# The first six in-projection tiles without the shift of h, the shift units behind them, x loaded first

## The chip, the cores and the metric

The kernel runs on the 8 cores of one Trainium2 chip, each with the same program and its own slice of the tokens; nothing is exchanged between cores. A time is the device time of the slowest core in microseconds (us). Engines are named as in the profile: PE (TensorE), with PEld for its weight loads, DVE (VectorE), ACT (ScalarE), POOL (GpSimd), SP (SyncE, which issues the transfers).

## What is computed

One layer of a streaming encoder, for 2048 prompt tokens and 8 running streams of 16 tokens. Cut to the part that the change touches:

```python
mod = jax.nn.silu(c) @ w_ada + b_ada
sh1, sc1, gt1, sh2, sc2, gt2 = jnp.split(mod, 6, axis=-1)
h = rms_norm(x, g_pre_mix) * (1 + sc1) + sh1
q, k, v, glu_a, glu_b, gate_att, gate_conv = jnp.split(h @ w_in, IN_SPLITS, axis=-1)
glu = glu_a * jax.nn.sigmoid(glu_b)
dw = causal_dwconv(glu, conv_hist, conv_w, conv_b)     # width 31
```

Behind it come windowed attention on q, k, v, the merge of the two branches, an output projection with a norm and a residual, and a gated MLP with a width-3 convolution. All of that is unchanged.

## The kernel before

Each core holds 256 prompt tokens, 128 tokens of halo ahead of them and 16 tokens of its stream: 400 columns (`XC`), with features on the partitions, so x is `xres`, 8 row tiles (`KD`) of 128 x 400. All large weights come as **units** of 128 x 1024 float32 (0.5 MB), two to a transfer (a pair, 1 MB), in the order that `unit_stream` lists. Four pairs fit in the landing buffer `raw`; SP issues pair n when both low parts of pair n - 4 are made. A unit is split in two: a float16 high part `w_hi` by ACT (L869), and the bfloat16 rest `w_lo` by POOL (L559) or DVE (L1114), as `low_by_vector` says. There are 16 slots for split units; a slot is free when PE has used its unit. A product is three matmuls for each 128 rows: high weight by high and by low h, low weight by high h (`split_product`, L577). h and its low part are made likewise by ACT and DVE.

The units ("ada", 0, k) and ("ada", 1, k) are the weights of the shift and of the scale of the first norm, one unit for each row tile k of h. PE multiplies them with the condition vector, 16 matmuls of 4 columns (`ada_product`, L603); `coefficients` on DVE turns the results into `mod`. The units ("in", n) are 30 tiles of the input projection: 0 to 3 two GLU pairs (gate and value, 304 columns), 4 to 7 q (274 columns), 8 k and 9 v (400 columns), 10 to 13 the other GLU pairs, 14 on the branch gates. `OUTER` = 6 tiles have banks of their own (`FIRST_RING`); tile 6 takes over bank 0, from tile 2, a GLU gate that ACT reads.

The front goes in four groups of two row tiles (`EARLY`). Of each group the four ada units come first, then two in tiles. When a group of h is ready, PE adds its two row tiles to all in tiles that have their weights (`first_tiles`), so the products start with the first rows of h and end soon after the last. For each group DVE makes coefficients, the three steps for the stream's columns (L1259 to L1261), the scaled rows (L1263) and, after ACT's float16 copy with the shift as bias (L909, L913), the low parts (L1269, L1272). Low parts of weights and the relative bias table (`prompt_bias`) stand between them.

Each engine works in the order written for it. ACT in particular goes through high parts up to `unit_ahead(t)` before it reads tile t: through the unit of tile 5 and `FIRST_LEAD` = 5 more for the outer tiles, `LEAD` = 10 ahead for later ones. The reading of a GLU gate is two tanh steps into `th` (L925, L927), of the value a product on DVE (L1288 to L1291). Then DVE does the 31 taps of the convolution in small lots behind each tile (L1305, L1308). Beside tile 10 (`ITEM_TILE`) attention begins (L704): it wants q, k and v read.

At the start SP issues the constants, pair 0, x in two halves, then pairs 1 to 3.

## Time and profile before

| what | value |
|---|---|
| median of 3 runs | 490.96 us (488.67 to 491.11) |
| profiled execution | 489.17 us, span 487.4 us on its slowest core (core 6) |
| spans of the cores | 473.8 to 487.4 us |
| busy on core 6 | PE 83%, DVE 71%, ACT 55%, POOL 51% |
| mean DMA rate | 181 GB/s, 88.23 MB |

All rows are of core 6. Busy time says how full an engine is, not what the others wait for; the chain does: it starts from the last instruction and goes back, at each step to what released it. The idle time in square brackets in a timeline row is what the engine waited before that row, with the releaser. A row of the timeline can merge several like instructions; "x2" is their count. PEclk and the granted clock give TensorE's clock as a share of 2.4 GHz.

### The profile page before, as it was taken

What the parts mean: (1) busy time and instruction counts of PE and PEld (TensorE: products, weight loads), DVE (VectorE), ACT (ScalarE), POOL (GpSimd) and SP (SyncE); (2) the same over time, 40 slices, a digit from 0 to 9 for tenths busy, and PEclk for the clock granted to TensorE, in tenths of its full rate; (3) what the DMA queues carried; (4) which work ended last, traced back from release to release, by engine and by line L of the source; (5) the groups of instructions that cost most, each with busy time, mean ns of one, the idle gap of its engine ahead of it and who ended that gap; (6) DMA issues with size and microseconds to landing.
All of it is one profiled execution on the core that took longest, in us unless ns stands there. A gap on an engine that the chain in (4) does not pass through costs nothing.

```text
span 487.4 us, 9560 instructions; the slowest of 8 cores (473.8 to 487.4 us)
## 1 busy us (share of the span) xinstructions
PE 406.3 (83%) x3773; PEld 323.3 (66%) x3773; DVE 346.4 (71%) x743; ACT 267.0 (55%) x561; POOL 248.7 (51%) x119
## 2 busy tenths in 40 slices
PE   5346398899979969969934769999999997999993
PEld 5234276477757857757834557888888886888773
DVE  2799957867898995884987968867787887222305
ACT  3656539657655644934535635776777677432010
POOL 1356747998672891463457533566566533331001
PEclk9999789999998997997975989999999999998885
DMA  7986783778650881754666106556445654045002
GB/s 226 338 244 237 235 280 99 276 232 274 225 180 21 270 286 50 225 208 173 249 198 258 75 1 210 225 210 221 173 175 173 231 201 174 1 174 121 1 1 91
DMA packets 15197, 88.23 MB, mean 181 GB/s; under 512 B 3216, under 2 KB 4496, under 8 KB 4912
## 3 DMA queue, kind: packets, MB, share of 16 engines
q1 hardware_dynamic: 15008, 87.47, 52.5%
q8 instruction: 30, 0.49, 0.4%
q14 instruction: 15, 0.12, 0.1%
q10 hardware_dynamic: 144, 0.14, 0.1%
HBM read 86.14 MB, written 1.54 MB: 180 GB/s over the span
## 4 chain that ended last, share of the span: by engine, by line
PE 47%; DVE 32%; ACT 9%; issue 6%; DMA 4%; SPq 0%; DVEq 0%; ACTq 0%
PE banks L577 41%; DVE w_lo L1114 7%; DVE banks L1308 4%; ACT w_hi L869 3%; DMA xres<-in_x 3%; DVE banks L1565 3%; DVE h_words L1272 2%; DVE h_words L1507 2%; PE banks L603 2%; DVE banks L1563 2%; DMA raw<-in_w 1%; ACT conv_words L1069 1%; DVE banks L1586 1%; PE banks L704 1%; PE banks L630 1%
## 5 line engine op out<-in xcount | busy, mean ns | idle before, releaser
L559 POOL TENSOR_TENSOR w_lo<-raw,w_hi 128x1024 bf16<-128x1024 f32 x108 | 245.5, 2292 | 197.4 <-ACT w_hi L869 197.3
L577 PE MATMUL banks<-h_words,w_hi 128*128 128x276 f16 (+3 forms) x1184 | 226.8, 294 | 23.3 <-DVE h_words L1272 10.1
L869 ACT ACTIVATE w_hi<-raw 128x1024 f16<-128x1024 f32 x153 | 156.0, 1051 | 43.4 <-DMA raw<-in_w 43.3
L577 PE MATMUL banks<-h_words,w_lo 128*128 128x276 f16 (+3 forms) x592 | 173.7, 293 | 0.0
L577 PEld LDWEIGHTS banks<-h_words,w_hi 128*128 128x128 f16 x1184 | 116.8, 101 | 59.0 <-DVE h_words L1272 11.1
L1114 DVE TENSOR_TENSOR w_lo<-raw,w_hi 128x1024 bf16<-128x1024 f32 x52 | 80.6, 1563 | 8.0 <-ACT w_hi L869 7.7
L577 PEld LDWEIGHTS banks<-h_words,w_lo 128*128 128x128 bf16 x592 | 59.6, 101 | 16.2
L577 PE MATMUL banks<-shared,w_hi 128*128 128x272 f16 x352 | 67.8, 297 | 2.8 <-DVE shared L1545 2.8
L1308 DVE SCALAR_TENSOR_TENSOR banks<-glu,cst,banks 128x304 f32<-128x304 f32 x116 | 53.3, 532 | 0.0
L577 PE MATMUL banks<-shared,w_lo 128*128 128x272 f16 x176 | 52.3, 297 | 0.0
L577 PEld LDWEIGHTS banks<-shared,w_hi 128*128 128x128 f16 x352 | 36.4, 104 | 11.8 <-DVE shared L1545 3.1
L603 PE MATMUL banks<-cond,w_hi 128*128 128x4 f16 x384 | 24.0, 166 | 11.9 <-DVE mod L1156 8.3
L603 PEld LDWEIGHTS banks<-cond,w_hi 128*128 128x128 f16 x384 | 23.0, 100 | 13.5 <-issue 8.8
L577 PE MATMUL banks<-merged_words,w_hi 128*128 128x274 f16 x128 | 25.5, 301 | 4.7 <-DVE merged_words L1453 4.7
L1477 DVE TENSOR_TENSOR banks<-banks,gated 128x274 f32<-128x274 f32 (+1 forms) x15 | 6.6, 442 | 29.9 <-ACT gated L1092 29.9
L1563 DVE TENSOR_SCALAR banks<-conv_words,cst 128x274 f32<-128x274 f32 x22 | 12.4, 566 | 20.0 <-ACT conv_words L1071 20.0
L1079 ACT ACTIVATE conv_words<-banks 128x274 f32<-128x274 f32 x22 | 8.8, 399 | 31.3 <-DVE banks L1565 31.3
L603 PE MATMUL banks<-cond,w_lo 128*128 128x4 f16 x384 | 23.7, 165 | 0.0
L1565 DVE SCALAR_TENSOR_TENSOR banks<-conv_words,cst,banks 128x274 f32<-128x274 f32 x44 | 22.3, 507 | 1.6
L577 PE MATMUL banks<-att,w_hi 128*128 128x274 f16 x128 | 22.9, 280 | 0.5 <-DVE att L1437 0.4
L603 PEld LDWEIGHTS banks<-cond,w_lo 128*128 128x128 bf16 x384 | 21.6, 99 | 0.7
L577 PEld LDWEIGHTS banks<-shared,w_lo 128*128 128x128 bf16 x176 | 18.2, 104 | 4.4
(175 smaller groups left out, 488.1 us busy)
## 6 DMA issues: line engine op xcount, KB each, us to landing
raw<-in_w SPq DMA_DIRECT2D x80, 1024.0 KB, 6.2
xres<-in_x SPq DMA_DIRECT2D x2, 800.0 KB, 12.2
out_y<-xres SPq DMA_DIRECT2D x3, 272.0 KB, 2.2
cst<-in_consts SPq DMA_DIRECT2D x1, 485.0 KB, 4.9
out_y<-xres ACTq DMA_DIRECT2D x1, 136.0 KB, 2.0
out_y<-xres SPq DMA_DIRECT2D x1, 136.0 KB, 2.2
bias_s<-merged_words SPq DMA_DIRECT2D x8, 5.0 KB, 5.7
out_kp<-kk SPq DMA_DIRECT2D x1, 64.0 KB, 6.6
```

Source lines behind the costliest of these rows:

```text
L559: nc.gpsimd.tensor_tensor(w_lo[:, SLOT[u]], raw_unit(u), w_hi[:, SLOT[u]], ALU.subtract)\
L577: ins = pe.matmul(out, a[:, SLOT[u], wk, :], moving[:, xpart, k0 + n, cols], start=start and n == part == 0, stop=stop and n == len(tiles) ...
L603: ins = pe.matmul(out, a[:, SLOT[u], kt, :], cond4[:, kt, :], start=kt == 0 and a is w_hi, stop=kt == KD - 1 and a is w_lo)
L869: act.activation(w_hi[:, SLOT[u]], raw_unit(u), ACT.Copy).then_inc(hi_done, 1)
L1079: act.activation(gelu, gconv, ACT.Gelu_apprx_tanh).then_inc(gelu_ready, 1)
L1114: dve.tensor_tensor(w_lo[:, SLOT[u]], raw_unit(u), w_hi[:, SLOT[u]], ALU.subtract).then_inc(lo_vector, 1)
L1272: dve.scalar_tensor_tensor(out=h[:, 1, k, 0:S0], in0=hx[:, k, 0:S0], scalar=mod[:, 0, k, 0:1], in1=h[:, 0, k, 0:S0], op0=ALU.add, op1=ALU. ...
L1308: ins = dve.scalar_tensor_tensor(out=acc_c if j < TAPS - 1 else dw[:, c, :], in0=src, scalar=tap, in1=acc_c, op0=ALU.mult, op1=ALU.add)
L1477: ins = dve.tensor_tensor(acc[:, 0:n] if k == KD - 1 else total, sq[:, 0, 0:n] if k == 1 else total, sq[:, k, 0:n], ALU.add)
L1507: ins = dve.scalar_tensor_tensor(out=h2[:, 1, k, c], in0=xres[:, k, src], scalar=mod[:, 4, k, stream:stream + 1], in1=h2[:, 0, k, c], op0= ...
L1563: own.link(dve.tensor_scalar(gconv, src, tap, fconv_b[:, i:i + 1], ALU.mult, ALU.add))
L1565: ins = dve.scalar_tensor_tensor(out=gconv, in0=src, scalar=tap, in1=gconv, op0=ALU.mult, op1=ALU.add)
```

## The change

1. **Stream.** All eight scale units come first, then in tiles 0 to 5, then all eight shift units. `low_by_vector` gives DVE the odd ones of both kinds and in tiles 0 and 3.
2. **Tiles 0 to 5** are products of the scaled rows alone, h without its shift (`hs`, a new buffer in the space of `gates`). They run whole, when all eight row tiles are ready, with no slices by groups. The shift's part of a tile is the same for all tokens of a stream: `shift`, in high and low parts, times the tile's weights, two columns (prompt and stream). PE makes these 6 x 24 matmuls after the last shift unit, DVE copies them to `in_bias`, and the readers of tiles 0 to 5 add them.
3. **The shift units' products** stand behind tiles 3, 4 and 5 (`SHIFT_BEHIND`). Only then is h itself made from `hx`, for tile 6 on.
4. **Tile order.** k and v become tiles 4 and 5, q tiles 6 to 9. `FIRST_RING` is (0, 5, 1, 4, 2, 6), so tile 6 takes over bank 0 from tile 0. GROUP = 4: two groups of four row tiles for scale and for shift.
5. **x first.** SP issues both halves of x before pair 0.
6. The first 32 columns of the GLU are masked on ACT (two steps on `th` in place of one), no longer on DVE.

```diff
 def unit_stream():
-    order = []
-    for g in range(EARLY):
-        order += [("ada", part, k) for k in (2 * g, 2 * g + 1) for part in (0, 1)] + MAIN[max(2 * g - 2, 0):2 * g]
-    first, late = 2 * EARLY - 2, 0
+    order = [("ada", 1, k) for k in range(KD)] + MAIN[:OUTER] + [("ada", 0, k) for k in range(KD)]
+    first, late = OUTER, 0
...
+SHIFT_BEHIND = ((), (), (), (0, 1), (2, 3), (4, 5, 6, 7))
...
-            return UNIT[TILES[t]] + LEAD if t >= OUTER else UNIT[TILES[OUTER - 1]] + FIRST_LEAD
+            return UNIT[TILES[t]] + LEAD if t >= OUTER else OUTER_END + 1 + FIRST_LEAD
...
             sp.dma_start(cst[:, :], consts).then_inc(consts_in, 16)
+            for some, arrived in ((slice(0, KD // 2), x_in), (slice(KD // 2, KD), x_rest_in)):
+                sp.dma_start(xres[:, some, :], x[:, some, :]).then_inc(arrived, 16)
...
+            for k in range(KD):
+                ada_product(UNIT["ada", 1, k])
+
+            pe.wait_ge(hs_ready, KD)
+            for t in range(OUTER):
...
+                u, cols = UNIT[TILES[t]], in_columns(t)
+                wait_low(pe, u)
+                split_product(tile_out(t, cols.stop - cols.start), u, range(KD), hs, 0, cols, True, True)\
+                    .then_inc(mm, 1)
+                for k in SHIFT_BEHIND[t]:
+                    ada_product(UNIT["ada", 0, k])
+
+            pe.wait_ge(shift_ready, 2)
+            for t in range(OUTER):
+                at = IN_BIAS_COL + 2 * t
+                ins = split_product(psum[:, IN_BIAS, at:at + 2], UNIT[TILES[t]], range(KD), shift, 0, slice(0, 2),
+                                    True, True)
+            ins.then_inc(in_bias_mm, 1)
...
+            high_parts(UNIT["ada", 0, 5])
+
+            def shifted_high(k):
+                act.activation(h[:, 0, k, 0:S0], hx[:, k, 0:S0], ACT.Identity, bias=mod[:, 0, k, 0:1])
+                act.activation(h[:, 0, k, S0:XC], hx[:, k, S0:XC], ACT.Identity, bias=mod[:, 0, k, 1:2])\
                    .then_inc(h_hi, 1)
...
+            act.wait_ge(shift_ready, 1)
+            for k in range(GROUP):
+                shifted_high(k)
+            high_parts(UNIT["ada", 0, 7])
+            act.wait_ge(shift_ready, 2)
+            for k in range(GROUP, KD):
+                shifted_high(k)
+            high_parts(OUTER_END + 2)
+            act.wait_ge(in_bias_ready, 1)
...
+            scale_rows(0)
+            for k in range(GROUP):
+                scaled_low(k)
+            vector_lows(UNIT["ada", 1, 7])
+            scale_rows(1)
+            for k in (4, 5):
+                scaled_low(k)
+            vector_lows(UNIT["in", 0])
+            for k in (6, 7):
+                scaled_low(k)
+            prompt_bias(1)
+            vector_lows(UNIT["ada", 0, 3])
+            shift_group(0)
+            for k in range(GROUP):
+                shifted_low(k)
+            vector_lows(UNIT["ada", 0, 7])
+            shift_group(1)
+            for k in range(GROUP, KD):
+                shifted_low(k)
+            dve.wait_ge(in_bias_mm, 1)
```

`scale_rows(g)` makes coefficients of the scale and the scaled rows of four row tiles, `scaled_low(k)` their low part behind ACT's float16 copy (`scaled_high`), `shift_group(g)` the coefficients of the shift and their two float16 parts, and `shifted_low(k)` the low part of h.

**ACT between the last rows of h and the first reading of a tile.** Before (L913 is the last high part of h, L869 the high parts of units 24, 25 and 26, L925 and L927 the reading of tile 0):

```order
L913 ACTIVATE h_words<-work,mod 128x384 [waits hx_ready] x2
L869 ACTIVATE w_hi<-raw 128x1024 [waits ada_mm,w_in0] x2
L869 ACTIVATE w_hi<-raw 128x1024 [waits ada_mm,w_in1]
L925 ACT_TABLE_LOAD
L925 ACTIVATE th<-banks 128x304 [waits mm]
L927 ACTIVATE th<-th 128x304 [waits gate_tanh]
```

The same place on ACT in the changed kernel (L936 and L937 are a shifted high part, L887 the high parts of units 22 and 23, then 24 to 27, L960 on the reading of tile 0):

```order
L936 ACTIVATE h_words<-work,mod 128x384
L937 ACTIVATE h_words<-work,mod 128x16
L887 ACTIVATE w_hi<-raw 128x1024 [waits ada_mm,w_in3] x2
L887 ACTIVATE w_hi<-raw 128x1024 [waits ada_mm,w_in0,in_bias_ready]
L887 ACTIVATE w_hi<-raw 128x1024 [waits ada_mm,w_in0]
L887 ACTIVATE w_hi<-raw 128x1024 [waits ada_mm,w_in1] x2
L960 ACT_TABLE_LOAD
L960 ACTIVATE th<-banks,in_bias 128x288 [waits mm]
L961 ACTIVATE th<-banks,in_bias 128x16
L968 ACTIVATE th<-th,keep_half 128x32 [waits gate_tanh]
L970 ACTIVATE th<-th 128x272
```

Four high parts now stand between the wait for the bias and the first reading, where three stood between h and the reading.

**DVE between the last two groups.** Before (L1269 and L1272 are low parts of h, L1227 and L1234 the bias table, L1151 on the coefficients of the last group):

```order
L1272 SCALAR_TENSOR_TENSOR h_words<-work,mod,h_words 128x384 [waits h_hi] x2
L1114 TENSOR_TENSOR w_lo<-raw,w_hi 128x1024 [waits hi_done]
L1227 COPY merged_words<-banks 64x4x64 [waits bias_mm]
L1227 COPY merged_words<-banks 64x4x64
L1234 COPY merged_words<-merged_words 128x4x64 [waits dve_own]
L1151 TENSOR_TENSOR ada_sum<-banks,cst 128x4 [waits ada_mm]
```

The changed kernel on DVE between the first and the second half of h (L1320 is the last shifted low part of group 0, L1158 the low parts of units 19 and 21, L1195 to L1314 coefficients and copies of the second group's shift):

```order
L1320 SCALAR_TENSOR_TENSOR h_words<-work,mod,h_words 128x384 [waits h_hi]
L1320 SCALAR_TENSOR_TENSOR h_words<-work,mod,h_words 128x16
L1158 TENSOR_TENSOR w_lo<-raw,w_hi 128x1024 [waits hi_done] x2
L1195 TENSOR_TENSOR ada_sum<-banks,cst 128x8 [waits ada_mm]
L1200 TENSOR_TENSOR mod<-banks,ada_sum 128x8 [waits dve_own]
L1313 CAST shift<-mod 128x8 [waits dve_own,mod_ready]
L1314 TENSOR_TENSOR shift<-mod,shift 128x8 [waits dve_own]
```

The last two odd shift units' low parts have moved behind the low parts of h, and the coefficients wait for PE's products of just these units.

## Rows read from the trace of the kernel before

**Rows 1.** The page's chain that ended last, by engine.

```profile
PE 47%; DVE 32%; ACT 9%; issue 6%; DMA 4%; SPq 0%; DVEq 0%; ACTq 0%
```

**Rows 2.** Busy time by stretch: us, PE, PEld, DVE, ACT, POOL, PEclk, DMA.

```profile
20.00:60.00 40.00, 20.92 (x256) 14.56 (x256) 37.97 (x55) 22.74 (x31) 27.14 (x11) 0.94 0.75 247
100.00:120.00 20.00, 20.00 (x203) 15.55 (x201) 15.09 (x43) 13.85 (x37) 18.86 (x10) 1.00 0.84 263
```

**Rows 3.** The chain in order of time: start us, us, what.

```profile
2.12 14.04 DMA xres<-in_x
...
19.89 1.51 PE banks L619 x8
...
55.87 4.85 DVE h_words L1272 x2
...
60.76 5.39 PE banks L577 x24
66.15 1.58 PE banks L603 x64
...
77.82 5.76 PE banks L577 x48
...
88.42 4.09 PE banks L577 x24
...
105.04 3.12 PE banks L577 x24
```

**Rows 4.** Timeline of ACT: start us, us, instruction, count, idle before it.

```profile
9.57 2.00 ACT L869 ACTIVATE w_hi<-raw 128x1024 f16<-128x1024 f32 x2 [3.70 <-DMA raw<-in_w]
...
24.43 2.00 ACT L869 ACTIVATE w_hi<-raw 128x1024 f16<-128x1024 f32 x2 [0.54 <-DMA raw<-in_w]
...
70.82 2.94 ACT L869 ACTIVATE w_hi<-raw 128x1024 f16<-128x1024 f32 x3
73.77 1.28 ACT L925 ACT_TABLE_LOAD   x1
...
75.52 0.46 ACT L927 ACTIVATE th<-th 128x304 f32<-128x304 f32 x1
```

**Rows 5.** Timeline of PE at tile 6 and at the scores beside tile 10.

```profile
77.82 0.39 PE L577 MATMUL banks<-h_words,w_hi 128*128 128x274 f16 x2 [1.36 <-ACT th L927]
...
94.85 0.37 PE L704 MATMUL banks<-kk,shared 64*128 64x128 f32 x1 [2.35 <-ACT vs L945]
```

**Rows 6.** The chain in order of time at the last convolution tap.

```profile
181.38 0.53 DVE conv_words L1308
```

**Rows 7.** What works on `raw` up to 100 us: ns min/median/max; transfers in us.

```profile
L869 ACT ACTIVATE w_hi<-raw x39: 1039/1041/1057, 9.6 to 96.6; 128x1024 f16<-128x1024 f32 x39
...
L1114 DVE TENSOR_TENSOR w_lo<-raw,w_hi x13: 1214/1220/3130, 10.7 to 93.4; 128x1024 bf16<-128x1024 f32 x13
...
DMA to landing us min/median/max: 4.6/7.0/20.1
```

**Rows 8.** Timeline of DVE in the last group and before the first scores.

```profile
67.77 0.23 DVE L1151 TENSOR_TENSOR ada_sum<-banks,cst 128x4 f32<-128x4 f32 x2 [3.80 <-PE banks L603]
...
69.13 1.13 DVE L1263 SCALAR_TENSOR_TENSOR work<-xres,mod,banks 128x384 f32<-128x384 f32 x2
...
70.42 1.15 DVE L1272 SCALAR_TENSOR_TENSOR h_words<-work,mod,h_words 128x384 f16<-128x384 f32 x2
...
101.50 0.69 DVE L1342 TENSOR_TENSOR merged_words<-banks,merged_words 128x512 f32<-128x512 f32 x1 [2.89 <-PE banks L704]
```

**Rows 9.** Timeline of POOL: low parts of weight units.

```profile
53.24 7.05 POOL L559 TENSOR_TENSOR w_lo<-raw,w_hi 128x1024 bf16<-128x1024 f32 x3 [3.00 <-ACT w_hi L869]
...
80.19 34.45 POOL L559 TENSOR_TENSOR w_lo<-raw,w_hi 128x1024 bf16<-128x1024 f32 x16 [3.06 <-ACT w_hi L869]
```

**Rows 10.** Busy time in two stretches after a wait of PE, columns as above.

```profile
60.76:65.20 4.44, 4.44 (x18) 2.61 (x19) 3.15 (x4) 1.22 (x2) 4.09 (x2) 0.51 0.64 234
94.80:99.40 4.60, 4.55 (x22) 2.94 (x23) 3.80 (x7) 1.06 (x1) 4.60 (x3) 0.63 0.97 313
```

More of the change, by code:

```diff
@@ L350, in streaming_layer @@
         ln_b_half = sb("ln_b_half", [P, CT])
+        keep_half = sb("keep_half", [P, 1])
+        shift = sb("shift", [P, 2, KD, 2], F16)
+        in_bias = sb("in_bias", [P, 2, OUTER, 2])
         acc = sb("acc", [P, XC])
@@ L1210, in _ @@
             own.mark(dve.tensor_scalar(ln_b_half[:, :], ln_b, 0.5, None, ALU.mult))
+            own.mark(dve.tensor_scalar(keep_half[:, :], keep, 0.5, None, ALU.mult))
             dve.wait_ge(tanh_ready, 1)
@@ L1257, in _, with scale_rows @@
+            def scale_rows(g):
+                ks4 = slice(GROUP * g, GROUP * (g + 1))
+                coefficients((1,), ks4.start, ks4.stop)
                 r = rstd("pre")
-                side = hx[:, ks2, S0:XC]
-                own.link(dve.tensor_tensor(side, xres[:, ks2, S0:XC], over_tiles(r[:, S0:XC], 2), ALU.mult))
-                own.link(dve.tensor_tensor(side, side, over_tokens(mod[:, 1, ks2, 1], SQ), ALU.mult))
-                dve.tensor_tensor(side, side, over_tokens(mod[:, 0, ks2, 1], SQ), ALU.add).then_inc(hx_ready, 1)
@@ L1262, in _ @@
-                for k in (2 * g, 2 * g + 1):
+                side = hx[:, ks4, S0:XC]
+                own.link(dve.tensor_tensor(side, xres[:, ks4, S0:XC], over_tiles(r[:, S0:XC], GROUP), ALU.mult))
+                dve.tensor_tensor(side, side, over_tokens(mod[:, 1, ks4, 1], SQ), ALU.mult).then_inc(hx_ready, 1)
+                for k in range(ks4.start, ks4.stop):
                     dve.scalar_tensor_tensor(out=hx[:, k, 0:S0], in0=xres[:, k, 0:S0], scalar=mod[:, 1, k, 0:1],
                                              in1=r[:, 0:S0], op0=ALU.mult, op1=ALU.mult).then_inc(hx_ready, 1)
-                if g % 2 == 0:
-                    vector_lows(UNIT["ada", 1, 3] if g == 0 else UNIT["ada", 1, 6])
@@ new lines, in _ @@
+            for k in range(GROUP):
[10 more added lines that the diff above has]
+            shift_group(0)
+            for k in range(GROUP):
+                shifted_low(k)
+            vector_lows(UNIT["ada", 0, 7])
@@ L1279, in glu_tile @@
+            shift_group(1)
+            for k in range(GROUP, KD):
+                shifted_low(k)
+            dve.wait_ge(in_bias_mm, 1)
+            both = psum[:, IN_BIAS, IN_BIAS_COL:IN_BIAS_COL + 2 * OUTER].rearrange("p (t s) -> p t s", s=2)
+            own.mark(dve.tensor_copy(in_bias[:, 0], both))
+            dve.tensor_scalar(in_bias[:, 1], both, 0.5, None, ALU.mult).then_inc(in_bias_ready, 1)
+            own.wait()
             def glu_tile(c):
@@ L1653 @@
     units = {
-        "in": np.concatenate([glu_units[:4], tiles(wq[:, pairs]), tiles(wk), tiles(wv), glu_units[4:],
+        "in": np.concatenate([glu_units[:4], tiles(wk), tiles(wv), tiles(wq[:, pairs]), glu_units[4:],
                               tiles(wga), tiles(wgb)]),
```

180 lines of the change are left out of this document (96 added, 84 removed).

## The prediction

> **What bounds the kernel now.** I read three views, in this order. First the page's chain by engine: TensorE (PE) 47%, VectorE (DVE) 32% [rows 1]. An average over stages with different limits says little about a change at the front, so next the busy time by stretch: from 20 to 60 us PE is busy half the time while DVE is nearly full, and from 100 us on PE is full [rows 2]. Then the chain in order of time: before tile 6 it runs through the second half of x, the squares, the norm, and again and again DVE; the low parts of h hold it for 4.85 us before PE resumes at 60.76, and the last slices end at 76.5, 1.36 before tile 6 [rows 3, 5]. What ends last before tile 6 is not PE: tile 6 wants bank 0, which ScalarE (ACT) must read first, and it starts at 77.82 [rows 3 to 5]. **The change is worth what it does to two moments: the start of tile 6 (77.82) and of the scores beside tile 10 (94.85) [rows 5].** From 100 us PE is full, and later the chain goes through DVE's last convolution tap at 181.38 [rows 6]; the taps stand on DVE in order behind all that came before. A delay at 95 us is thus carried to the end; I find no later wait that takes it up.
>
> **x first.** One pair of weight units (1 MB) is taken out of x's way. Behind the constants ACT waited 3.7 us for that pair [rows 4], so the second half of x lands near 12.4 instead of 16.16, the first pair near 16.2, and the later ones as before. Squares and sums take 3.7, token sums 1.5 [rows 3]: 17.6. ACT now has two high parts ahead of the root, and their pair lands at 16.2: root at 18.4. The norm's small steps and its spread, some 3 us, are done before 23. But the next step wants the low part of unit 3, whose pair is no earlier; DVE does units 1 and 3 after the root's steps, 1.2 each and up to 3.1 [rows 7]: 23.8. Product and coefficients 1.2 (1.36 from 67.77 to 69.13 with three side steps [rows 8]): 25.0.
>
> **Whole rows, one after another.** DVE makes, for each of 8 row tiles, the scaled row in 0.53 and its low part in 0.57 (two rows took 1.13 from 69.13, two low parts 1.15 from 70.42) [rows 8], with the lows of units 5, 7 and 8 between. Group 0 with its side 27.5, its low parts 29.9, units 5 and 7 (the pair of 7 lands at 24.43 as before [rows 4]) 33.2, product and coefficients 34.6, group 1 37.1, low parts and unit 8 40.6. PE starts tile 0 at **41**, bounds 38 (nothing held) and 43.5 (each low part held by GpSimd, POOL). A row on the holding: two low parts of h took 4.85 us from 55.87 while POOL ran three units from 53.24, and 1.15 at 70.42 with POOL idle [rows 3, 8, 9]. The Trainium skill (SBUF — State Buffer, where it tells of the shared port pair) says that a DVE instruction with two SBUF inputs and a GpSimd instruction shut each other out, and that the loser waits for the whole instruction. By that rule every one of the 16 new low parts can be held; the trace agrees in the two rows just named, and the start would be the 43.5 of the upper bound.
>
> The tiles then run whole. Tile 0 is cold: 24 matmuls took 5.39 from 60.76, at a granted 0.51 [rows 3, 10]. Three of 304 columns take 3.12 each, two of 400 columns 4.09, four shift products 0.4 each [rows 3]: 41 + 5.4 + 9.4 + 8.2 + 1.6 = **65.6**, some 10 before the old end. POOL's low parts for them, 2.15 each (34.45 for 16) [rows 9], are not late.
>
> **The shift chain, now in series behind them.** Products 0 to 3 end at 61.4, behind tile 4. Coefficients and shift copies on DVE, 1.0: 62.4. ACT writes four shifted highs of 0.67 (0.53 and a sliver): 65.1, and only then the highs of units 20 and 21, 1.04 each [rows 7]: 67.1. DVE has units 19 and 21 behind its four shifted low parts: 67.0 and 69.0. So the last product, for which PE has been free since 65.6, ends at 69.6; coefficients and copies 70.6. The bias products are 144 matmuls of two columns. The trace has none of two; the nearest row is 64 of four columns in 1.58, 24.7 ns each [rows 3]: 3.6. The bounds are 1.8 (half, by columns) and 5 (a colder clock); I take the row. 74.2, DVE's copies 0.4: 74.6. ACT meanwhile writes four shifted highs, 73.3, and units 22 and 23, 75.4. Then the piece I count for most: **ACT's order puts the highs of units 24 to 27 behind the bias wait and ahead of the first tanh**, 4.0 us. Before, three of them (2.94) stood there while ACT waited for PE anyway [rows 4]; now nothing covers them: 79.4. Table load and the reading of tile 0 took 73.77 to 75.98 [rows 4], with two small instructions more 2.4. Tile 6 starts at **81.8, against 77.82: +4.0**. Queued behind that wait on ACT are all tile readings, and with them DVE's taps, which start near 85.
>
> **From there to tile 10.** Tile 6 was warm before; now PE has been idle over 7 us. After the long wait before 60.76 it ran for 4.4 us at 0.51 [rows 10], a loss of 2.1. K and V (400 columns) have moved ahead, so tiles 8 and 9 save 1.2 each. PE: 4.9 + 2.8 + 0.4 + 2.9 + 0.4 + 2.9 from 81.8 is 96.1. ACT: tile 2's reading waits for DVE's first product, 83.7; K and V 85.0; then ten highs (10.0) and four q readings, some 0.85 each: 98.4. The scores start at 98.5, against 94.85: +3.7, after a gap of 2.4 us as before (2.35 [rows 5]), so with the same cold start (0.63 in that stretch [rows 10]). Transfers are in time if they land in 4.6 us, and cost up to 2.4 if they take the median 7.0 [rows 7]. POOL's 16 units back to back, 2.15 each from 80.19, had the unit of tile 12 ready near 93, 12 us before its start at 105.04 [rows 3, 9]; it is now some 4 later, not enough to matter. DVE was idle 2.89 before 101.50 [rows 8], so its taps are no later than PE's scores.
>
> **The sum:** +4.0 at tile 6, +2.1 clock, -2.4 fewer columns: **+3.7**. The profiled execution took 489.17 (span 487.4 and 1.8 around it), 0.4% under the median of 490.96. On its own scale the sum is 492.9; beside the median it is **494.7**, which I give. 52%, its own range 493 to 497.
>
> **Rivals.**
> 1. *The clock stays up.* The bias products keep PE at its upper level until tile 6 (-2.1), and tile 10 starts warm (-1.8): 494.7 - 3.9 = 490.8. For it: the clock was still 1.00 after the 1.36 us gap before 77.82, where two tiles ran their 48 matmuls in 5.76 [rows 3, 5]. Against it: the waits before 60.76 and before 94.85 both dropped it [rows 10]. 18%.
> 2. *Faster: the front is shorter than I count.* DVE is all there is between 25 and 41. If none of its low parts is held, PE starts at 38 or before, and every later step down to tile 6 follows one for one: 494.7 - 3.0 = 491.7, and with a warm clock 488. It ends faster from a first tile at about 37 on. For it: the norm comes 6 us sooner. Against it: the pair of unit 7 lands at 24.43 whatever x does [rows 4], and 13 DVE steps follow. 12%.
> 3. *Worse: the queues behind the shift are late.* POOL holds DVE at units 19 and 21 (+2), and the pairs that ACT needs before tile 9's reading land in 7 us (+2.4): 499. It decides if tile 10's scores start after 102. 18%.
>
> **Range and chances.** 8 in 10: 489.0 to 499.0, which leaves out most of rival 2 and part of 3. A measurement of this kernel tells about 0.5%, 2.5 us, from no change. Faster by more 0.12; within it 0.26, rival 1 and the low edge of the forecast; slower 0.62.
>
> **What would show it.** Right: the first matmul on `shared` near 41 and the last near 65; a gap of over 5 us on PE between the two-column matmuls and tile 6, ended by ACT's reading of tile 0; eight high parts on ACT between 65 and 80; tile 6 near 82, at a low clock; tile 10's scores near 98.5. Wrong: tile 6 at or before 78; a first tile after 44; tile 10's scores within 1 us of 94.85. If the scores are 4 us late and the end is not, the carrying on to the end was wrong.

## The result and the profile after

| | before | after |
|---|---|---|
| median | 490.14 us (488.67 to 491.11, 4 runs) | 495.84 us (494.35 to 497.05, 4 runs) |
| ratio, 95% interval | | 1.0108 [1.0065, 1.0151] |
| profiled execution | 489.17 us, span 487.4 | 494.35 us, span 492.5 |

The change costs 1.1%: slower, by 5.7 us. The forecast was 494.7. In some executions further down half of the cores ran at a lower clock from some 300 us on: they are left out of the ratios and of every mean called "counted", and runs 5 to 8, where nearly all executions were so, are read up to 300 us only.

**The chain.** The page of after, its chain that ended last by engine, against [rows 1], and under it the first lines of the same chain in order of time (start us, us, what), against [rows 3]:

```profile
PE 37%; DVE 32%; ACT 13%; DMA 9%; issue 6%; POOL 2%; SPq 0%; DVEq 0%; ACTq 0%
```

```profile
2.12 14.15 DMA raw<-in_w
...
20.65 5.45 DVE w_lo L1158 x2
...
31.62 4.61 POOL w_lo L574
...
43.71 14.90 PE banks L592 x96
...
68.88 4.21 DVE w_lo L1158 x2
...
79.34 3.88 ACT w_hi L887 x4
...
90.46 4.23 POOL w_lo L574 x2
94.75 7.66 DMA raw<-in_w
```

PE has lost ten points of the chain (it was 47%), and ACT and the transfers have gained them. The chain starts with the weight pair now, not with x, so x has left it. Four of the pieces shown are low parts of weight units, on DVE and POOL, and the last wait before tile 10 is for a transfer that stands behind two low parts of POOL.

**PE at three places**, from its timeline of after; the last two answer to [rows 5]:

```profile
43.71 0.69 PE L592 MATMUL banks<-shared,w_hi 128*128 128x304 f16 x2 [6.43 <-DVE shared L1308]
...
86.06 0.62 PE L592 MATMUL banks<-h_words,w_hi 128*128 128x274 f16 x2 [7.42 <-POOL w_lo L574]
...
105.25 1.22 PE L712 MATMUL banks<-kk,shared 64*128 64x128 f32 x4 [5.38 <-ACT qz L981]
```

Tile 6 starts at 86.06 instead of 77.82, tile 10's scores at 105.25 instead of 94.85, after an idle time of 5.38 instead of 2.35. Busy time by stretch (columns as in [rows 2]; the first two answer to [rows 10], the last two to [rows 2]):

```profile
86.06:90.50 4.44, 4.44 (x25) 3.10 (x26) 2.84 (x8) 3.72 (x10) 3.98 (x3) 0.62 0.62 181
105.25:110.00 4.75, 4.75 (x19) 3.11 (x20) 3.61 (x7) 1.02 (x1) 4.75 (x2) 0.51 0.85 208
20.00:60.00 40.00, 22.35 (x269) 17.28 (x270) 30.07 (x39) 20.18 (x25) 26.01 (x10) 1.00 0.64 216
100.00:120.00 20.00, 14.47 (x116) 10.51 (x116) 15.05 (x30) 12.00 (x32) 18.21 (x9) 0.83 0.87 231
```

DVE, nearly full from 20 to 60 before (37.97 of 40), has 10 us of slack there now. It was relieved and little came of it: PE did only 1.4 us more in that stretch (22.35 against 20.92). From 100 to 120 PE has lost 5.5 of its 20 us.

**ACT and DVE between the halves of h**, from their timelines of after; ACT's rows answer to [rows 4]:

```profile
67.98 1.99 ACT L887 ACTIVATE w_hi<-raw 128x1024 f16<-128x1024 f32 x2
...
77.44 5.77 ACT L887 ACTIVATE w_hi<-raw 128x1024 f16<-128x1024 f32 x6
83.23 1.28 ACT L960 ACT_TABLE_LOAD   x1
84.53 0.50 ACT L960 ACTIVATE th<-banks,in_bias 128x288 f32<-128x288 f32 x1
```

```profile
20.57 5.52 DVE L1158 TENSOR_TENSOR w_lo<-raw,w_hi 128x1024 bf16<-128x1024 f32 x2
...
68.79 4.28 DVE L1158 TENSOR_TENSOR w_lo<-raw,w_hi 128x1024 bf16<-128x1024 f32 x2
```

Eight high parts stand between 67.98 and the table load, as the prediction said. But two low parts on DVE take 5.52 and 4.28, where two of 1.22 would have taken 2.4. The second figure is the same on all eight cores; the first lies between 2.35 and 5.59, 4.4 on the mean, so the core shown is among the slowest there.

**All cores.** The page is of one core. For comparing kernels, the table gives for each the mean over the eight cores of when a group of instructions first starts: the first scaled row (L1303 of after), the first tanh with its table load (L960), tile 10's scores (L712), the first modulated x1 (L1587), and the mean and the longest of the spans.

| kernel | first row | first tanh | scores | x1 | mean span | longest |
|---|---|---|---|---|---|---|
| before | 29.9 | 73.3 | 94.8 | 259.6 | 481.6 | 487.4 |
| after | 27.3 | 82.3 | 103.5 | 266.8 | 489.4 | 492.5 |

The scores are 8.7 us later and the mean span is 7.8 longer; but the slowest core lost only 5.1. Of the views by core, before and then after:

```profile
core 0: 473.8 us, clock 0.943
...
core 5: 483.7 us, clock 0.885
core 6: 487.4 us, clock 0.918
```

```profile
core 0: 488.4 us, clock 0.922
...
core 5: 492.5 us, clock 0.920
core 6: 491.7 us, clock 0.925
```

The cores of before lie up to 13.6 apart, those of after 6.4, so the longest stands 5.8 above the mean before and 3.1 above it after. In the other three executions of after it stands 6.0, 4.8 and 4.7 above, so this one flatters it. In the busy time by stretch of before, core 5 shows 0.81 from 100 to 180 while PE is never idle; in after the same core shows 0.91 and 0.96:

```profile
100.00:140.00 40.00, 40.00 (x338) 29.40 (x335) 29.62 (x75) 25.05 (x68) 26.50 (x14) 0.81 0.65 212
140.00:180.00 40.00, 40.00 (x334) 30.23 (x333) 34.69 (x83) 23.70 (x47) 26.65 (x13) 0.81 0.48 168
```

```profile
100.00:140.00 40.00, 34.47 (x307) 26.19 (x308) 30.95 (x72) 26.05 (x69) 33.96 (x17) 0.91 0.74 223
140.00:180.00 40.00, 37.25 (x347) 29.36 (x346) 36.32 (x87) 23.22 (x56) 22.36 (x11) 0.96 0.47 165
```

Before, four of the eight cores (2 to 5) ran these 80 us at 0.81; of after none did. The Trainium skill (TensorE: Matmul & The Clock Gate, Part 1) states that a die (four cores) goes as a whole to 13/16 of its clock, 0.81, once three of its cores do dense matmuls. The trace agrees in the number but not in the extent: two cores of each die show 0.81 and the other two 1.00 from 100 to 140, cores 6 and 7 with PE just as full (40.00 of 40), and the measurement decides.

The low clock is no accident of one execution. On the occasion of runs 1 to 3, 22 of the 72 cores in the counted executions of before have a mean clock under 0.905, and their spans are 5.7 us longer than those of the others (484.5 against 478.8); of runs 1 to 3, variants of after, none of 136 has. Whether the fuller PE draws the low clock or the low clock makes PE full is not shown.

### The profile page after: what moved, and what is told of

Read it like the earlier page. It is cut to its first block, busy times and chain, and to the rows that moved or that the text cites. A ratio compares the mean times of both kernels' runs of the same rounds, so it can differ in the third digit from the quotient of the medians.

```text
span 492.5 us, 9858 instructions; the slowest of 8 cores (486.1 to 492.5 us)
## 1 busy us (share of the span) xinstructions
PE 403.8 (82%) x3917; PEld 325.3 (66%) x3917; DVE 343.5 (70%) x739; ACT 273.5 (56%) x579; POOL 252.7 (51%) x120
## 4 chain that ended last, share of the span: by engine, by line
PE 37%; DVE 32%; ACT 13%; DMA 9%; issue 6%; POOL 2%; SPq 0%; DVEq 0%; ACTq 0%
PE banks L592 31%; DMA raw<-in_w 9%; DVE w_lo L1158 8%; ACT w_hi L887 5%; DVE banks L1381 4%; DVE banks L1638 3%; POOL w_lo L574 2%; DVE h_words L1580 2%; PE banks L618 2%; DVE banks L1636 2%; ACT conv_words L1113 1%; PE banks L712 1%; DVE banks L1659 1%; PE banks L645 1%; PE banks L811 1%
## 5 line engine op out<-in xcount | busy, mean ns | idle before, releaser
L574 POOL TENSOR_TENSOR w_lo<-raw,w_hi 128x1024 bf16<-128x1024 f32 x109 | 249.5, 2306 | 204.4 <-ACT w_hi L887 204.2
L592 PE MATMUL banks<-h_words,w_hi 128*128 128x276 f16 (+2 forms) x1088 | 202.9, 289 | 15.2 <-POOL w_lo L574 7.4
L887 ACT ACTIVATE w_hi<-raw 128x1024 f16<-128x1024 f32 x153 | 156.2, 1052 | 41.9 <-DMA raw<-in_w 41.7
L592 PE MATMUL banks<-h_words,w_lo 128*128 128x276 f16 (+2 forms) x544 | 156.8, 288 | 0.0
L592 PEld LDWEIGHTS banks<-h_words,w_hi 128*128 128x128 f16 x1088 | 107.4, 100 | 44.0 <-DVE h_words L1580 7.7
L592 PE MATMUL banks<-shared,w_hi 128*128 128x272 f16 (+2 forms) x448 | 86.6, 296 | 10.3 <-DVE shared L1308 6.4
L1158 DVE TENSOR_TENSOR w_lo<-raw,w_hi 128x1024 bf16<-128x1024 f32 x51 | 80.1, 1584 | 5.6 <-ACT w_hi L887 5.3
L592 PE MATMUL banks<-shared,w_lo 128*128 128x272 f16 (+2 forms) x224 | 66.1, 295 | 0.0
L592 PEld LDWEIGHTS banks<-h_words,w_lo 128*128 128x128 bf16 x544 | 54.2, 100 | 13.3
L592 PEld LDWEIGHTS banks<-shared,w_hi 128*128 128x128 f16 x448 | 45.0, 101 | 23.1 <-DVE shared L1308 6.5
L592 PE MATMUL banks<-merged_words,w_hi 128*128 128x274 f16 x128 | 24.0, 289 | 4.3 <-DVE merged_words L1526 4.3
L592 PEld LDWEIGHTS banks<-shared,w_lo 128*128 128x128 bf16 x224 | 22.7, 101 | 6.3
```

The costliest lines, as they stand in the source:

```text
L574: nc.gpsimd.tensor_tensor(w_lo[:, SLOT[u]], raw_unit(u), w_hi[:, SLOT[u]], ALU.subtract)\
L592: ins = pe.matmul(out, a[:, SLOT[u], wk, :], moving[:, xpart, k0 + n, cols], start=start and n == part == 0, stop=stop and n == len(tiles) ...
L887: act.activation(w_hi[:, SLOT[u]], raw_unit(u), ACT.Copy).then_inc(hi_done, 1)
L1158: dve.tensor_tensor(w_lo[:, SLOT[u]], raw_unit(u), w_hi[:, SLOT[u]], ALU.subtract).then_inc(lo_vector, 1)
```

## The experiments

A theory and its rivals, as they stood after the first look. **A**, the prediction's: four high parts that ACT does ahead of the first tanh are uncovered, and their 4 us are the loss. **B**: what ends last at tile 10 is the stream, that is, the row of low parts on POOL and the pairs that wait for its buffers, whatever ACT does first. Beside these stood two prices, that of the cold clock and that of DVE and POOL holding one another up.

A ratio compares a run with before on the same chip and occasion. The moments come from one profiled execution each, on several occasions, and these differ by themselves: with the same front, the first row comes at 27.3, 26.9, 27.0 and 27.0 in after and runs 1 to 3, and at 26.1 and 26.0 in runs 6 and 7. A difference of 1 us at a moment says nothing between them.

### 1. The readings ahead of the high parts

```
-FIRST_LEAD = 5
+FIRST_LEAD = 1
```

> The changed kernel with the high parts of units 24 to 27 behind ACT's reading of tiles 0 to 5 instead of ahead of it (FIRST_LEAD 1). By my prediction's step (these four high parts, 3.9 us on ACT from 79.3, are uncovered) tile 6 starts 4 us sooner and the time falls by some 4 us, to about 492. By the rival (ACT's whole queue of high parts, and the weight stream behind it, is what ends last at tile 10) tile 6 starts 4 us sooner, but the four high parts and their low parts on POOL come just as much later: the scores beside tile 10 stay at 103 to 105 and the time stays at 495 to 497.

496.2 us, ratio 1.0175 [1.0111, 1.0239]. First tanh 78.6, scores **106.4**, x1 270.2, mean span 492.3. The tanh came 3.7 us sooner, nearly the four high parts' 3.88, and the scores came 2.9 *later*. The timelines of ACT and POOL in this run (core 5, as in all that follow unless said):

```profile
84.50 7.68 ACT L887 ACTIVATE w_hi<-raw 128x1024 f16<-128x1024 f32 x8
94.67 1.06 ACT L887 ACTIVATE w_hi<-raw 128x1024 f16<-128x1024 f32 x1 [2.50 <-DMA raw<-in_w]
```

```profile
77.46 4.20 POOL L574 TENSOR_TENSOR w_lo<-raw,w_hi 128x1024 bf16<-128x1024 f32 x2 [6.57 <-ACT w_hi L887]
85.64 22.86 POOL L574 TENSOR_TENSOR w_lo<-raw,w_hi 128x1024 bf16<-128x1024 f32 x10 [3.97 <-ACT w_hi L887]
```

Tile 6 starts 3.8 us sooner on the mean of the cores (81.4 against 85.2). But the high parts are not saved, they move behind the readings; POOL runs out of them for 3.97 us, and the pairs behind it come later (2.50 us of waiting for a transfer). A falls as a price: the four high parts ahead of the tanh are not 4 us to be had. Where they stand, they feed the row that ends last.

### 2. The last shift units ahead of the shifted rows

```
-            high_parts(UNIT["ada", 0, 5])
+            high_parts(UNIT["ada", 0, 7])
...
-            vector_lows(UNIT["ada", 0, 3])
+            vector_lows(UNIT["ada", 0, 7])
```

(with the later call of each removed)

> The changed kernel with the high parts of units 20 and 21 ahead of ACT's shifted highs, and the low parts of units 19 and 21 ahead of DVE's first shift coefficients. My theory (the last shift products wait for them from tile 5's end to 73.7) expects the second half of the shift to be ready near 71 instead of 74.6, tile 6 and the scores beside tile 10 3.5 to 4 us sooner, the time near 492. By the rival that the weight stream is the bound, the transfers of the pairs behind units 18 to 21 start some 7 us sooner, the waits of ACT on transfers between 93 and 103 (2.85 us) go as well, and the gain is 6 us or more, to 490.

490.86 us, ratio 1.0063 [1.0028, 1.0099]. First tanh 78.7, scores **100.0**, x1 264.1, mean span 486.5. The tanh is as early as in 1, but here the scores gain 3.5, as the first theory expected (the rival wanted 6 us or more; by the ratios of after and of this run it is 2.2), and the mean span 2.8. POOL's row from unit 22 on in the timeline of after, and in that of this run:

```profile
78.56 11.44 POOL L574 TENSOR_TENSOR w_lo<-raw,w_hi 128x1024 bf16<-128x1024 f32 x5 [6.57 <-ACT w_hi L887]
```

```profile
72.40 11.43 POOL L574 TENSOR_TENSOR w_lo<-raw,w_hi 128x1024 bf16<-128x1024 f32 x5 [9.32 <-ACT w_hi L887]
```

On this core (5) the scores follow at 105.25 and 98.97: **26.7 and 26.6 us behind the start of POOL's row.** That fits theory B. By itself it doesn't decide, as the first tanh is just as constant (21.2 and 21.3 us ahead of the scores); it is run 1 that separates them: there POOL's row starts where it does in after (77.7 on the mean of both), the tanh 3.7 sooner, and the scores come no sooner. POOL starts this row when ACT gives it unit 22, which ACT's order puts behind the second half of the shifted rows.

### 3. Both

> Both of the two edits. If both costs are in series, as my prediction had them: some 8 us less than the changed kernel, near 488, level with or under the kernel before. If only the place of the shift units counts: the same time as with that edit alone, within 1 us.

493.4 us, ratio 1.0118 [1.0013, 1.0222]. First tanh 74.6, hardly behind before's 73.3; scores 102.8, x1 267.0, mean span 489.6. Neither expectation came true: against run 2 the tanh gains 4.1 and the scores lose 2.8, as in 1 against after. The start of tile 6 can be brought back to that of the kernel before (77.4 on the mean of the cores, 77.3 before), and the kernel is still 1% slower.

### 4. x behind the first pair again

```
+                if n == 0:
+                    for some, arrived in ((slice(0, KD // 2), x_in), (slice(KD // 2, KD), x_rest_in)):
+                        sp.dma_start(xres[:, some, :], x[:, some, :]).then_inc(arrived, 16)
```

(instead of ahead of the loop)

> The changed kernel with x loaded behind the first pair again. My theory: the norm comes 3.5 to 4 us later, with it DVE's low parts of units 1 and 3 (they stand behind the root's steps), so the first tile starts 3 to 4 us later and the time rises by as much, to 499. The rival, that the pairs of units 6 and 7 bound the front whatever x does, expects the first tile and the time unchanged within 1 us.

Two of four executions counted, 497.3 and 499.1 us: ratio 1.0211 [1.0105, 1.0317]. First row 30.5, PE starts tile 0 at 46.3 on the mean of the cores instead of 43.2, scores 106.8, x1 270.5, mean span 492.9. Of what the change does, "x first" is a gain, of 3.3 at the scores and 3.5 in the mean span; the rest of the change costs all the more, 12 at the scores against before.

### 5 and 9. x first, alone, in the kernel before

```
+            for some, arrived in ((slice(0, KD // 2), x_in), (slice(KD // 2, KD), x_rest_in)):
+                sp.dma_start(xres[:, some, :], x[:, some, :]).then_inc(arrived, 16)
...
-            high_parts(1)
...
-            vector_lows(0)
```

(the loads of x inside the loop removed; the two other lines prepared parts of the first pair, which has not landed by then)

> The kernel before with x issued ahead of the weight pairs and nothing else of the change (the high part of unit 1 and the low parts of unit 0's partners are no longer made ahead of the norm, since no pair has landed by then). Theory A (the front of x is worth what it gave in the changed kernel): with x behind pair 0 the changed kernel lost 3.3 at the scores beside tile 10 on the mean of the cores (106.8 against 103.5), so here the sums of squares end at 15 instead of 18.7, the first tanh comes at 70 to 71 instead of 73.3, the scores at 91.5 to 93 instead of 94.8, and the time falls by 2 to 3 to 487 to 488. Theory B (what ends last in the kernel before is ScalarE's queue of high parts and the weight stream behind it, which loses by pairs landing later): the pairs start some 3 later, so the scores come at 95 to 97 and the time is the same or up to 2 longer (490 to 492).

> The kernel of run e5_x_first_only again (the kernel before with x issued first), since half of the cores there were disturbed late in most runs; up to the first modulated x1 they were not: scores at 93.3 and x1 at 256.7 on the mean of the cores, against 94.8 and 259.6 before. Theory A (that gain is carried to the end): the mean span is 2.5 to 3 below the kernel before and the time 486.5 to 488, ratio 0.993 to 0.996. Theory B (it is given back on the slowest core, which waits behind something else late): the mean span falls but the time stays at 489.5 to 491.

Run 5: first row 29.3, scores 93.3, x1 256.7; its shortest execution took 485.61 us, the shortest of before on that occasion 485.38. Run 9, timed over 12 runs: **487.99 us, ratio 0.9957 [0.9922, 0.9992]**; scores 94.4, x1 260.1, mean span 481.7. This is the only kernel here that beats both, by 0.4%, as theory A of run 9 had it. Over the counted executions of that occasion the mean span fell by 1.3 (482.9 to 481.6) and the longest by 1.8. The gain at the scores is smaller than in the changed kernel (1.5 and 0.4, no more than occasions differ by), and the first row comes only 0.6 and 0.2 sooner; that this is because it wants the units of shift and scale here is argued, not tested. Six of run 9's eight cores ran at 0.81 from 100 to 180; core 0 in the busy time by stretch:

```profile
100.00:140.00 40.00, 40.00 (x326) 29.32 (x327) 29.32 (x76) 25.65 (x68) 27.79 (x14) 0.81 0.70 223
```

### 6. A warm array

```
+FILL = 24
...
+            pe.wait_ge(in_bias_ready, 1)
+            for _ in range(FILL):
+                pe.matmul(psum[:, IN_BIAS, 128:256], ones[:, :], ident, start=True, stop=True)
```

> The changed kernel with 24 matmuls of 128 x 128 in float32 put between the bias products and tile 6, into a part of the bank that nothing reads; nothing else is changed. Tests the price of the clock: in the changed kernel TensorE idles from 78.5 to 86.1 and tiles 6 to 9 run at a granted clock of 0.62, against 0.63 at the scores of before. Theory A (the prediction's: the lower clock costs 2.1 and this is carried on): the stretch of tiles 6 to 9 shows 1.00, tile 9 ends some 2 earlier, the scores come at 101 to 102 on the mean of the cores instead of 103.5, time 493.5 to 494. Theory B (the scores wait for ScalarE's queue and the weight stream, not for TensorE): the clock rises all the same but the scores stay at 103 to 104, time 495 to 496.

Busy time of PE in this run, at the place where after had none for 7.42 us, and PE's timeline at the scores:

```profile
79.00:84.00 5.00, 4.89 (x44) 4.52 (x44) 2.11 (x3) 4.15 (x8) 5.00 (x3) 1.00 0.61 213
```

```profile
101.46 1.22 PE L716 MATMUL banks<-kk,shared 64*128 64x128 f32 x4 [6.65 <-ACT qz L985]
```

The clock is up, and tiles 6 to 9 are done sooner, but PE then idles 6.65 instead of 5.38. The scores come at 102.5 against 103.5, and the first tanh, ahead of any effect, at 81.4 against 82.3: from tanh to scores it is 21.1 against 21.2. **The 2.1 us that the prediction added for the cold clock from tile 6 on are worth nothing at the scores.** The cold start at the scores themselves was not touched. (POOL's row starts at 75.15 here, 26.3 ahead of the scores.)

### 7. ACT's high parts in the wait for the shift

```
-            high_parts(UNIT["ada", 0, 5])
+            high_parts(UNIT["ada", 0, 7] + 4)
...
-            high_parts(UNIT["ada", 0, 7])
+            high_parts(UNIT["ada", 0, 7] + 6)
```

(on top of run 2)

> The changed kernel with the low and high parts of units 19 to 21 ahead of the shifted rows (as in the run e2_units_first, 490.86 us, scores at 100.0 on the mean of the cores) and in addition ScalarE's high parts of units 22 to 25 ahead of its wait for the shift, 26 and 27 behind its first four shifted rows. Theory A (what ends last at the scores is ScalarE's row of high parts, then the pairs behind the buffers that they free): ScalarE has its idle time between 61 and 74 filled with 4 to 6 of work, the first tanh comes at 75 to 76 instead of 78.7, the pairs behind are issued 3 to 4 sooner, the scores come at 96 to 97, time 487 to 488, below the kernel before. Theory B (the pairs land no sooner than the units are needed: the stream, not ScalarE, is the bound): the first tanh comes sooner but the scores stay at 99.5 to 101, time 490 to 492. Theory C (the shifted rows are late behind the four high parts, 0.96 each): the second half of the shifted products starts 2 to 4 later and gives back the gain, time 492 to 494.

First tanh 79.8, scores 99.4, x1 261.6: 0.6 and 2.5 better than run 2, but its front came 1.1 sooner for no reason of the edit, and the tanh is 1.1 later where 3 sooner was expected. Its shortest execution took 492.57 us against 485.38 of before on that occasion, so it is no gain. Partly theory C: on core 5 the first shifted row starts at 67.35, in run 2 at 63.34. The other part was not foreseen: the eight low parts of the shifted rows took 7.44 on DVE beside POOL; run 10 shows it plainer.

POOL did units 22 to 25 well ahead here, and that did not bring the scores forward either. Its row behind ACT's first readings, in this run and in after:

```profile
86.68 19.83 POOL L574 TENSOR_TENSOR w_lo<-raw,w_hi 128x1024 bf16<-128x1024 f32 x9 [12.30 <-ACT w_hi L887]
```

```profile
90.46 17.72 POOL L574 TENSOR_TENSOR w_lo<-raw,w_hi 128x1024 bf16<-128x1024 f32 x8 [0.47 <-ACT w_hi L887]
```

POOL idled 12.30 us for a high part that ACT makes only after it has read tiles 0 to 5. So B's "whatever ACT does first" goes too far: the pair that ends last needs ACT's readings done as well.

### 8. All low parts of the scale units on VectorE

```
-            return k % 2 == 1
+            return part == 1 or k % 2 == 1
```

(for the scale units as in the kernel before: the change had given half of their low parts to POOL)

> The changed kernel with the low parts of all scale units on VectorE instead of half of them on GpSimd. Tests the longer low parts at 20.6 (two on VectorE beside those of GpSimd took 5.52, GpSimd's for unit 6 took 4.59). Theory A (VectorE and GpSimd hold one another up while both convert): the low parts of units 1 and 3 and their like on VectorE take 1.2 each where GpSimd is idle, 4 of them 4.9, less than the two did; the first rows come no later than 27.3 and tile 0 starts at or before 43.7. Theory B (a low part on VectorE costs 2.1 to 2.8 whatever GpSimd does): four take 8.5 to 11, the first rows come at 30 to 33 and tile 0 at 46 to 49, the time rises to 498 to 500.

The timeline of DVE behind the root:

```profile
18.72 4.62 DVE L1158 TENSOR_TENSOR w_lo<-raw,w_hi 128x1024 bf16<-128x1024 f32 x4
```

Four low parts with POOL idle take 4.62, 1.16 each; in after two beside POOL took 5.52 on this core and 4.4 on the mean. First row 25.4, first tanh 80.4, scores 101.4, x1 265.0. Against after these are 1.8 to 2.1 us sooner, but run 6, from the same occasion and unchanged up to tile 6, has 26.1, 81.4, 102.5 and 266.5: the edit gave 0.7 to 1.5 of it. Sharing the work between the two engines was no faster than giving it all to one.

### 10. The three together

(the edits of runs 2 and 8, and of run 7 the high parts of units 22 and 23 ahead of the wait for the shift and of 24 and 25 behind the first four shifted rows)

> The changed kernel with three of the edits together: low parts of all scale units on VectorE (run e8: scores 101.4 against 103.5, x1 265.0 against 266.8), units 19 to 21 ahead of the shifted rows (run e2: scores 100.0, x1 264.1), and ScalarE's high parts of units 22 and 23 ahead of its wait for the shift, 24 and 25 behind the first four shifted rows (of run e7: x1 261.6). Theory A (the three hold up different things, so their gains add): scores at 96 to 98, x1 at 259 to 260.5, time 487 to 489, level with the kernel before or 1 to 3 below it. Theory B (they all end in the same wait, for ScalarE's row of high parts and the pairs behind them): scores at 99 to 100, x1 at 262 to 264, time 490 to 492.

491.0 us, ratio 1.0035 [1.0005, 1.0065]; scores 101.2, x1 263.9, mean span 485.7. Worse at the scores than run 2 alone; the mean span of the counted executions is 2.2 above before and the longest 1.5. The low parts of the shifted rows on DVE (four rows in two pieces each) and POOL beside them, in the timelines of this run on core 5, and behind them DVE of run 2:

```profile
65.67 8.78 DVE L1320 SCALAR_TENSOR_TENSOR h_words<-work,mod,h_words 128x384 f16<-128x384 f32 x8 [2.05 <-ACT h_words L937]
```

```profile
64.06 4.54 POOL L574 TENSOR_TENSOR w_lo<-raw,w_hi 128x1024 bf16<-128x1024 f32 x2 [0.68 <-ACT w_hi L887]
68.77 4.44 POOL L574 TENSOR_TENSOR w_lo<-raw,w_hi 128x1024 bf16<-128x1024 f32 x2 [0.18 <-ACT w_hi L887]
```

```profile
64.18 2.88 DVE L1319 SCALAR_TENSOR_TENSOR h_words<-work,mod,h_words 128x384 f16<-128x384 f32 x8 [0.88 <-ACT h_words L937]
```

The same eight instructions take 8.78 us beside POOL and 2.88 without it. So it is on core 1 too; cores 2, 3 and 7 show 5.63, and on 0, 4 and 6 the eight take 2.88 but the four small steps on the shift ahead of them (L1313 and L1314, 0.17 each alone) take 1.5 to 2.1 each. Every core loses some 6 to 7.5 us to POOL, at one place or the other. ACT's high parts of units 22 to 25 used idle time, but each of them wakes POOL, and POOL then holds DVE where DVE is on the path.

### 11 and 12. Run 10 without the early high parts

```
-            return k % 2 == 1
+            return part == 1 or k % 2 == 1
```

(on top of run 2)

> The run e10_combined without ScalarE's early high parts: units 19 to 21 ahead of the shifted rows, and all scale units' low parts on VectorE; 22 and up stay behind the second wait for the shift. In e10 those early high parts set GpSimd to work at 64.1, just as VectorE began its eight instructions for the shifted low parts: these took 8.78 beside it, against 2.88 in the run e2_units_first, where GpSimd was idle from 63 to 72. Theory A (VectorE and GpSimd shut each other out, and that ate e10's gain): with GpSimd idle again the eight instructions take 2.9, the first tanh comes near 77.5, the scores at 97.5 to 99 on the mean of the cores (e2: 100.0, less the 1.5 to 2 of e8's front), x1 at 262 to 263, time 487.5 to 489.5. Theory B (the low parts on VectorE take back later what they give at the front, so they do not add to e2): the scores stay at 99.5 to 101.5, x1 at 263.5 to 265, time 490.5 to 492.

> The kernel of run e11_units_and_lows again. There the scores came at 98.7 and x1 at 260.4 on the mean of the cores, as theory A had them, but all cores showed a granted clock of 0.90 in the long full stretch from 300 to 420, where the kernel before on another chip showed 1.00, and the time was 499.4. Theory A (the 0.90 belongs to that chip on that day, not to the kernel): here the stretch from 300 to 420 shows 0.97 or more on the undisturbed cores, x1 comes at 260 to 262, the mean span is 483 to 485 and the time 487.5 to 489.5, ratio 0.995 to 1.002. Theory B (a stretch before 260 without lower clocks makes the chip grant less later): 0.90 shows again, and the time is 495 to 500, ratio 1.012 or more.

The front came as theory A of run 11 had it: the eight instructions take 2.88 again, first tanh 78.2 and 79.0, scores 98.7 and 99.5, x1 260.4 and 262.1, the scores 4 to 5 ahead of after; run 11's are the earliest of all versions of the changed kernel. But the time was 499.42, ratio 1.0146 [1.0065, 1.0226], and 503.55, ratio 1.0119 [1.0072, 1.0166]. All cores showed less clock in the full stretch behind x1; the busy time by stretch of core 4 in run 11 and of core 0 in run 12:

```profile
340.00:380.00 40.00, 40.00 (x301) 31.39 (x300) 31.18 (x88) 27.68 (x66) 25.32 (x11) 0.87 0.56 209
```

```profile
340.00:380.00 40.00, 40.00 (x285) 30.76 (x283) 26.89 (x73) 24.77 (x60) 23.39 (x10) 0.81 0.53 185
```

before has 1.00 there, on another chip. The two chips these ran on were slower for the kernel before as well (492.17 and 498.51 us), with a mean clock of 0.902 and 0.889 over its executions there (0.917 on the occasion of runs 1 to 4); runs 11 and 12 have 0.892 and 0.879. There is no profile of before on them. Theory B of run 12 (low clock again, ratio 1.012 or more) is nearly met by the numbers. Yet whether this version draws the low clock or only met it stays open; by its runs it is slower than before.

## Why the prediction was right, and where it was not

The sign was right and the total close (494.7 for 495.84). The delay itself was not as close: 3.7 us forecast, 5.7 measured, and in the profiled execution 492.9 forecast and 494.35 measured. And this closeness is in part luck: the scores were forecast 3.7 us later and came 8.7 later on the mean of the cores (10.4 on the core shown), and the slowest core then lost less than the mean, which was not forecast. The two misses cancel in the total.

- **Tile 0 at 41: mis-sized, 43.7 on the core shown, 43.2 on the mean.** The two low parts at 20.6 were priced at 1.2 each, up to 3.1, and took 5.52, and POOL's for unit 6 took 4.61 beside DVE. The prediction cited the rule that bears on this and put the hold on the low parts of h; these were not held (four in 2.02 from 29.94 with POOL idle, the two groups of shifted ones in 2.87 and 2.88). It was the units' own low parts, now side by side on the two engines. Part of the miss belongs to this execution: with the same front runs 6 and 7 start tile 0 at 41.9 and 41.8 on the mean. Without the sharing (run 8) it is 41.1.
- **Tiles 24.6 us, shift products, bias products 3.6: right.** The tiles end at 68.7 (25.0 us), and the bias products take 4.0 (74.64 to 78.64). Four tiles took 14.90 against 14.8 summed, tile 0 among them 5.43 (43.71 to 49.14) against 5.4: it was as slow as priced, though the granted clock of that stretch is 1.00 in the record.
- **Low parts of units 19 and 21 done at 69.0: mis-sized, 73.1.** 2.7 of it is tile 0's delay; the rest is that the two took 4.28, beside POOL's 2.89 from 69.10. The bias products end at 78.6, 4.4 behind the forecast.
- **Tile 6 at 81.8: 86.06.** The step from the bias products on was right (7.4 us against 7.6 summed); the 4.3 by which it is late was inherited. As a cost of tile 6, "the piece I count for most" was right too: run 1 takes the four high parts away and tile 6 starts 3.8 sooner. As a price of the change that could be had back by itself it fell: the scores come 2.9 later there and the mean span is 3 longer.
- **Tile 6 to scores, 16.7 us: 19.2.** The sum was made for PE (with +2.1 for the clock) and for ACT. Neither is the bound by itself. It is POOL's row of low parts, 2.1 to 2.3 us each, and each pair is issued only when two are done: SP issues them at 90.07, 94.75, 98.94 and 103.11. The prediction looked at this row and called its delay "not enough to matter". Rival 3 named both of its terms, POOL's hold at 19 and 21 and the late pairs, and its condition, scores after 102, was met (105.25). As a mechanism it came closer than the forecast, which got the total right and the scores wrong by 6.7 us.
- **Carried on one for one: nearly held on the mean of the cores** (8.7 at the scores, 7.8 at the end; runs 1 to 4 against before: 11.6 and 10.7, 5.2 and 4.9, 8.0 and 8.0, 12.0 and 11.3). It held less for the slowest core, which the time is made of: against before on their occasion, runs 1 to 3 are 11.9, 4.8 and 8.3 longer on the mean span of the counted executions, but 8.9, 2.9 and 6.4 on the longest. A third of before's cores there had the low clock and were 5.7 us longer, and those of the variants had not. This doesn't explain the two cores of the profiles (+10.4 at the scores, +5.1 at the end): core 6 of before, its longest, ended 227.5 behind its x1 (the mean core 222.0) and is not one of the four at 0.81. Why it took so long stays open.
- **Rival 1 (the clock stays up): fell** by the trace (0.62 at tile 6, 0.51 at the scores), and run 6 shows that its 2.1 at tile 6 would not have reached the scores. Its 1.8 at tile 10 was not tested.
- **Rival 2 (a shorter front): fell**; it wanted tile 0 at 37, and the earliest of all versions (run 8) has 41.1 on the mean.

So why is the change slower? x first does help (3.3), and DVE is relieved. But the shift, taken out of the first tiles, comes back as a chain in series behind them, and both ACT's first readings and unit 22, the first of the units that tiles 6 and up are made of, stand behind it on ACT. POOL sits idle for 6.57 us before its row, and tile 10 follows that row by some 26.5 us in after and in runs 2, 6 and 8 (25.3 and 25.0 in 11 and 12, 28.5 in run 1, where the row has a hole of 3.97).

This rule holds only where the row starts behind the shift. What runs 1, 2, 7 and 10 have in common is the last link: ACT's first high part behind its readings, two low parts on POOL, the pair that may then be issued, its two high parts, the reading of tile 9. In after the two ways into that link nearly tie: POOL ends the units before it at 90.00, and ACT's readings let it go on at 90.46. Readings sooner alone (1 and 3) leave POOL's row to do; POOL's row sooner alone (7 and 10) leaves it idle for 12.30 and 4.89 us before 86.68 and 88.81. Run 2 shortens the chain ahead of both, and gains. From that low part to the scores it is 14.8 us in after, 14.7 in run 2, 14.1 in run 10, 12.6 in run 7, 20.3 in run 1, where four more units come first, and 14.7 in before, whose tiles stand in another order (from 80.19, [rows 9], to 94.85). How much of the loss the series of steps for the shift makes beyond the 3.5 us that run 2 took out of it was not tested.

## What to carry to other kernels

Before pricing a delay in front of a stage, find out which stream feeds it, and measure from the start of that stream's slowest row: here a tile that started 4 us sooner brought the next stage 3 us later, since what had stood ahead of it in the queue had fed POOL. Where two streams nearly tie, look for what stands ahead of both. Filling an engine's idle time is not free if its output wakes another one: look at what that one shares with the engine on the path. And do the sum for the mean core as well as for the slowest one: a loss that all cores had reached the longest span only in part here. Lastly, compare a moment with a run of the same occasion; half of what run 8 seemed to gain was there without its edit.

## What the runs showed of the hardware

- DVE's low parts of a shifted row can be slowed threefold by GpSimd: 8.78 against 2.88 for eight instructions, on two of eight cores of run 10. A step of 0.17 us on 128x8 took 2.05 (L1314). Two weight units split by DVE beside POOL took 2.35 to 5.59, four without it 4.62; POOL's own rose from 2.12 to 4.6. The Trainium skill (SBUF — State Buffer, on the shared port pair) says that the two shut each other out, with the loser waiting for the whole instruction; the trace agrees, and here the price ate up what POOL took over.
- Four cores of before and six of run 9 had PE busy for 39.8 us or more of each 40 from 100 to 180, at a granted 0.81; cores 6 and 7 of before had it as full from 100 to 140 at 1.00. From the scores to x1 core 5 needed 166.7 in before, at 0.81, and 163.4 in after; cores 0 and 1 of before, at 1.00 from 100 to 140, needed 160.8 and 162.6.
- The same kernel before had medians of 488.79, 489.5, 490.14, 492.17 and 498.51 us on five occasions, and 496.65 on that of runs 5 to 8, so times were compared within one occasion.
